# FFN seams of a fused transformer block: four residual-row buffers, reordered queues, down-weight low parts on GpSimd

## The chip, the core and the metric

The kernel runs on one NeuronCore of a Trainium2 chip. The metric is the device time of one execution in microseconds. TensorE (PE) multiplies, VectorE (DVE), ScalarE (ACT) and GpSimd (POOL) do the elementwise work, and SyncE (SP) issues most of the transfers between the chip's main memory and the on-chip memory; GpSimd issues the others. Each engine works through its own queue of instructions in order, and the queues meet only at semaphores.

## What is computed

The reference is one transformer block with T = 2048 tokens and 1024 features: three kinds of attention, a projection, a residual sum with a normalisation, and a convolutional gated feed-forward part. Only the last part is touched here:

```python
def conv_glu_ffn(h, w_up, conv_w, conv_b, w_down):
    u = h @ w_up                                  # 1024 -> 2 x 2816
    u = causal_depthwise_conv(u, conv_w, 3 taps) + conv_b
    a, b = jnp.split(u, 2, axis=-1)
    return (jax.nn.gelu(a, approximate=True) * b) @ w_down

    x = x + rmsnorm(mix, g_mix_post[l])
    f = conv_glu_ffn(rmsnorm(x, g_ffn_pre[l]), w_up[l], conv_w[l], conv_b[l], w_down[l])
    x = x + rmsnorm(f, g_ffn_post[l])
```

## The kernel before

Everything concerned lies in `mix_ffn`. Matrix products work on numbers split into a high and a low part: ScalarE copies the high part (a rounding), another engine subtracts it from the original to get the low part, and TensorE sums high x high, low x high and high x low, three matmuls for one.

**Front (16 row blocks t).** For each block of 128 tokens TensorE projects the attention's output; ScalarE takes roots, VectorE normalises, adds the residual and normalises again, TensorE transposes the result (`turn_h`), and ScalarE moves it out of the output banks (`take_h`, L2012). The sum x1 goes to main memory.

**Up steps (two halves of 1024 tokens, hf = 0 and 1, 22 steps each, numbered n = 0 to 43).** The up product is done as seven smaller products in the manner of Strassen (`PRODUCTS`, L1595). The weights' side needs sums S1 to S4 and high and low parts of A11, A12, A22, S1 to S4. GpSimd makes the sums and the low parts (`sums_a`, `sum_b`, `lower_a`, L1874 to L1906), ScalarE the high parts (`upper_a11`, `upper_a22`, `upper_s12`, `upper_s34`). The tokens' side has seven tiles B11, T3, B21, B22, T1, T2, T4, made once per half: VectorE sums them, ScalarE makes the high parts (`upper_b`, in the order `SPLIT_ORDER`) and VectorE the low parts (`lower_b`, L2247). The high part of B22 lies in the tile `norms`. For each step ScalarE and VectorE empty the output banks into u (`take_p1`, `take_c11`, `add_p6`, `add_p7`, `add_p5`, `take_c21`, `take_c12`), the three taps of the convolution follow, a gelu, and a product (`gate`), and the result goes to main memory as one of the 22 rows of g.

**Down quarters (q = 0 to 3, two for each half, 22 steps each; m = 0 to 43 counts through a half).** Each step loads a block of w_down and a block of g into one of six slots, ScalarE makes both high parts, VectorE both low parts (`split_down`, L2316, the second of its two instructions at L2322 for w), and TensorE runs 24 matmuls: six for each of four token tiles. The order is step by step, but for the last `LAST` = 2 steps, which go tile by tile so that tiles finish one after the other (`down`, L2486). A slot is loaded again when TensorE has done its step (`dn_done`). For each finished tile ScalarE sums squares (`squares`), GpSimd makes the reciprocal root (`statistics`, two small instructions), VectorE scales the banks (L2332, which also frees them, `f_taken`) and adds the residual row (L2336), and GpSimd stores the result (`store`, L1933).

**What orders the work around the change.** The residual rows x1 come back through two buffers, x2[0] and x2[1], which share their place with u. GpSimd's queue is written out by hand: `store(t)` waits for VectorE's sum, issues the store, then waits for it to land and loads row t + 2 into the same buffer; `statistics` of the next tile but one stand behind that:

```python
for t in range(t0, t0 + TILES):
    statistics(t)
    if t > t0:
        store(t - 1)
store(t0 + TILES - 1)
```

Between quarter 1 and step 22 (called NF in the code, the first of the second half) GpSimd's first sums and low parts of the new step stand between the statistics of quarter 1, and the first writers of u (`take_c11` at L2072, `add_p7` at L2265) wait for the stores of both buffers. B's tiles for the second half are made during quarter 1 (`SUM_AT`, `UPPER_AT`, `LOWER_AT`: at which m the sums, high and low parts stand), from rows that GpSimd loads back during quarter 0 (`load_rest`, eight loads, each behind two more down steps).

## Time and profile before

| | |
|---|---|
| Three runs | 3308.28, 3317.53 and 3315.11 us; median 3315.11 |
| Profiled execution | 3312.45 us; span of its trace 3310.7 us |
| TensorE busy | 3161.1 us, 95% of the span, 16306 matmuls |
| VectorE, ScalarE, GpSimd busy | 1799.1 us (54%), 1370.2 us (41%), 1052.8 us (32%) |
| Feed-forward part with its front | 1714 to 3310.7 us of the span |
| Up steps | 1932 to 2361 and 2607 to 3046 us |
| Down quarters 0 and 1; 2 and 3 | 2361 to 2607; 3046 to 3292 us |

Times in rows are microseconds from the span's start, the first number of a timeline row being the start and the second the duration. "L2510" is line 2510 of the kernel. In square brackets stands how long the engine had been idle before the instruction, and what ended that wait. A row with "x24" merges 24 instructions in sequence. Matmuls overlap a little, so TensorE's busy time is that of its queue, not of its peak rate. Names of tiles: w_small holds u and the residual rows, near the first half of the convolution's results, f_norms the high part of B22, kc_f one intermediate sum (e in the code), f_wt and f_raw the weights.

### The profile page before, as it was taken

The numbers are of one execution on the slowest core, as the hardware profiler recorded it, in microseconds if no ns is written. First come the engines' busy times: TensorE is split into PE (matmuls) and PEld (weight loads), VectorE is DVE, ScalarE is ACT, GpSimd is POOL, SyncE is SP. The second block draws the span as 40 slices with busy tenths as digits, with TensorE's granted clock in tenths as the row PEclk, the third lists the DMA queues.
The fourth block names the chain that finished last, engine by engine and source line by source line (L and its number), as shares of the span: only waits on it lengthen the run. The fifth ranks groups of instructions, "written<-read, shape, count | busy, mean of one in ns | idle before, by whom it ended". The sixth has DMA issues, their size and how long they took to land. (4 is left out here: it accounts for less than half of the span.)

```text
span 3310.7 us, 44372 instructions
## 1 busy us (share of the span) xinstructions
PE 3161.1 (95%) x16306; PEld 2559.8 (77%) x16306; DVE 1799.1 (54%) x3698; ACT 1370.2 (41%) x2510; POOL 1052.8 (32%) x724
## 2 busy tenths in 40 slices
PE   8999999998998989999989989999999899999997
PEld 6888888887776776666668868888887688888876
DVE  5111101103776877777764577777645387777342
ACT  5111111113766776666653444444434244434331
POOL 0111111010000004443120078888200498885010
PEclk9999999999999999999999999999999999999999
DMA  5344432227879863342134532222455322223452
GB/s 179 125 143 146 143 118 77 72 66 192 196 173 217 194 143 77 90 118 65 31 108 127 155 108 77 83 89 78 158 195 188 101 89 83 88 78 127 156 184 105
DMA packets 223095, 409.15 MB, mean 124 GB/s; under 512 B 93120, under 2 KB 124096, under 8 KB 210880
## 3 DMA queue, kind: packets, MB, share of 16 engines
q1 hardware_dynamic: 212736, 366.78, 37.2%
q0 software_dynamic: 10144, 39.53, 3.7%
q8 instruction: 132, 2.16, 0.3%
q14 instruction: 83, 0.68, 0.1%
HBM read 287.79 MB, written 126.84 MB: 125 GB/s over the span
## 5 line engine op out<-in xcount | busy, mean ns | idle before, releaser
L2510 PE MATMUL f_banks<-f_wt 128*128 128x512 f32 x1776 | 410.3, 391 | 9.1 <-DVE near L2332 9.1
L2510 PEld LDWEIGHTS f_banks<-f_wt 128*128 128x128 f32 x1776 | 335.1, 189 | 80.6 <-DVE near L2332 10.7
L504 PE MATMUL z_banks<-h_hi,z_w_hi 128*128 128x512 f32 x972 | 381.2, 392 | 0.0
L504 PE MATMUL z_banks<-h_hi,z_w_lo 128*128 128x512 f32 x972 | 378.4, 389 | 0.0
L1905 POOL TENSOR_TENSOR f_wt<-f_wt_f,f_wt 128x1024 fp32r<-128x1024 f32 x132 | 314.5, 2407 | 58.9 <-ACT f_wt L2031 57.9
L1385 ACT ACTIVATE w_small<-w_small,a_stats 128x128 f32<-128x128 f32 (+3 forms) x510 | 256.8, 517 | 107.6 <-DVE a_stats L1471 79.1
L328 POOL TENSOR_TENSOR z_w_lo<-z_w_raw,z_w_hi 128x1024 fp32r<-128x1024 f32 x33 | 78.8, 2387 | 644.7 <-ACT z_w_hi L271 644.7
L2481 PE MATMUL f_banks<-low,f_wt 128*128 128x512 f32 x704 | 274.8, 390 | 0.0
L422 DVE TENSOR_TENSOR st_lo<-z_banks,st_hi 128x512 fp32r<-128x512 f32 x76 | 52.4, 692 | 384.0 <-ACT st_hi L317 307.8
L317 ACT ACTIVATE st_hi<-z_banks 128x512 fp32r<-128x512 f32 (+1 forms) x100 | 59.8, 598 | 448.0 <-PE z_banks L504 324.9
L2308 DVE SCALAR_TENSOR_TENSOR near<-w_small,vk,near 128x1024 f32<-128x1024 f32 x88 | 231.2, 2627 | 1.7
L1471 DVE CUSTOM_DVE_ANT_0 w_small<-a_s_ps,near 128x128 f32<-128x128 f32 (+2 forms) x456 | 165.8, 392 | 106.0 <-PE a_s_ps L1271 85.0
L1315 PE MATMUL a_ot_ps<-a_turned_w,vs 128*64 128x256 f32 (+3 forms) x1452 | 220.9, 427 | 0.0
L1282 PE MATMUL a_t_ps<-idt,w_small 128*128 128x128 f32 x1092 | 215.4, 283 | 4.8 <-DVE a_turned_w L1374 2.6
L2481 PE MATMUL f_banks<-f_oo,f_wt 128*128 128x512 f32 x704 | 216.9, 389 | 0.6 <-ACT kc_f L2065 0.6
L504 PEld LDWEIGHTS z_banks<-h_hi,z_w_lo 128*128 128x128 f32 x972 | 182.6, 188 | 37.0
L504 PEld LDWEIGHTS z_banks<-h_hi,z_w_hi 128*128 128x128 f32 x972 | 182.7, 188 | 36.8
L1374 ACT ACTIVATE a_turned_w<-a_t_ps 128x512 f32<-128x512 f32 (+3 forms) x255 | 137.3, 546 | 157.2 <-PE a_t_ps L1282 157.2
L2308 DVE SCALAR_TENSOR_TENSOR w_small<-w_small,vk 128x1024 f32<-128x1024 f32 x88 | 160.7, 1826 | 62.0 <-ACT w_small L2091 62.0
L504 PE MATMUL z_banks<-h_lo,z_w_hi 128*128 128x512 f32 x488 | 190.0, 389 | 0.0
L504 PE MATMUL z_banks<-low,z_w_hi 128*128 128x512 f32 x484 | 188.7, 390 | 0.0
L2446 PE MATMUL f_banks<-f_wt,f_oo 128*128 128x512 f32 x768 | 179.3, 392 | 1.4 <-DVE f_wt L1868 1.4
(281 smaller groups left out, 6944.3 us busy)
## 6 DMA issues: line engine op xcount, KB each, us to landing
f_wt_f<-in_w_ffn SPq DMA_DIRECT2D x74, 512.0 KB, 4.0
low<-z_hi SPq DMA_DIRECT2D x48, 512.0 KB, 7.8
f_raw_f<-in_w_ffn SPq DMA_DIRECT2D x22, 1024.0 KB, 4.8
f_wt_f<-in_w_ffn SPq DMA_DIRECT2D x22, 1024.0 KB, 5.3
g_up<-near SPq DMA_DIRECT2D x44, 512.0 KB, 2.6
f_wt_f<-g_up SPq DMA_DIRECT2D x88, 256.0 KB, 4.3
z_hi<-st_hi SPq DMA_DIRECT2D x84, 256.0 KB, 2.7
z_lo<-st_lo SPq DMA_DIRECT2D x84, 256.0 KB, 3.3
```

The lines of the kernel that those rows point to most:

```text
L328: pool.tensor_tensor(w_lo[:, k], w_raw[:, k], w_hi[:, k].bitcast(F32), ALU.subtract).then_inc(wlo_done, 1)
L504: last = pe.matmul(banks[:, 4 * k + n, :], w[:, k, c, :], h[c][:, tok], start=(c == order[0] and q == 0), stop=(c == DC - 1 and q == 2))
L1282: ins = pe.transpose(t_ps[:, b % TB, i, :], weights(n)[:, x * P:(x + 1) * P], idt[:])
L1315: ins = pe.matmul(ot_ps[lines, at:at + count * P], values, rows, start=(x == mine[0]), stop=(x == mine[-1]), skip_group_check=True)
L1374: ins = eng.activation(out, src, ACT.Copy) if e == 0 else eng.tensor_copy(out, src)
L1385: act.activation(weights(n), weights(n), ACT.Exp, bias=negm[:, n % 32:n % 32 + 1], scale=-1.0, accum_out=total).then_inc(weighed, 1)
L1471: dve.tensor_tensor_reduce(weights(n)[:, a:z], s_ps[:, c % SB, 0:z - a], table[:, at + a:at + z], -0.125, floor, ALU.add, ALU.min, low).th ...
L1905: pool.tensor_tensor(a_lo(n, first, count), src, a_hi(n, first, count).bitcast(F32), ALU.subtract)\
L2308: dve.scalar_tensor_tensor(out=acc[b], in0=u[:, b, i:HALF + i], scalar=cw[:, b, i, j:j + 1], in1=acc[b], op0=ALU.mult, op1=ALU.add).then_i ...
L2446: last = pe.matmul(mix[:, k, n * 512:(n + 1) * 512], oo[:, k, part, c, :], w_part(w, c)[:, n, :], start=(c == 0 and i == 0), stop=(c == DC ...
L2481: last = pe.matmul(banks[:, 4 * (n % 2) + bank, :], w[:, c * P:(c + 1) * P], rows[:, c * 512:(c + 1) * 512], start=(first and c == 0 and x ...
L2510: last = pe.matmul(banks[:, 2 * t + n, :], g[:, tok], w[:, n, :], start=(d == 0 and x == 0), stop=(d == NF - 1 and x == 2))
```

## The change

The change does the following.

- The residual rows get four buffers: the two in the place of u and two in the tile `norms`. They are loaded four at a time, by GpSimd behind down step 3 (first four tiles of a half) and behind step 28 (next four). Each buffer has semaphores of its own.
- In GpSimd's queue the four statistics of a quarter stand together ahead of its stores. In quarters 0 and 2 the statistics stand ahead of the low part of step 25, the stores behind step 26. At the change of halves two stores stand ahead of the last two low parts of step NF and two behind them.
- The stores of the last four row blocks are issued by SyncE.
- The low parts of the down weights are made by GpSimd (`lower_w`) and no longer by VectorE. The eight `load_rest` stand behind the low parts of steps 4 to 11.
- The high and low part of B22 for the second half are made within step NF, after stores of buffers 2 and 3, not in quarter 1.
- In quarter 3 the last four steps go tile by tile, not the last two.
- In the front `take_h` stands at the end of ScalarE's work for a row block, and for the last one the high parts of A11, A22, S1 and S2 stand ahead of two high parts of B.

```diff
@@ -1585,7 +1585,7 @@
 NF = 22
-LAST = 2
+LAST = (2, 2, 2, 4)
 TILES = 4
@@ -1596,8 +1596,8 @@
 SUM_AT = {18: 0, 19: 1, 20: 2, 27: 3}
-UPPER_AT = {26: 0, 28: 1, 29: 2, 30: 3, 31: 4, 32: 5, 33: 6}
-LOWER_AT = {28: 0, 30: 1, 31: 2, 32: 3, 33: 4, 34: 5, 35: 6}
+UPPER_AT = {26: 0, 28: 1, 29: 2, 30: 3, 31: 4, 32: 5}
+LOWER_AT = {28: 0, 30: 1, 31: 2, 32: 3, 33: 4, 34: 5}
@@ -1628,7 +1628,7 @@
         y2, gp2 = acc
-        x2 = narrow[:, 0:2 * D].rearrange("p (k n) -> p k n", k=2)
+        x2 = (narrow[:, 0:D], narrow[:, D:2 * D], norms[:, 0, :], norms[:, 1, :])
         junk = narrow[:, 3 * D + 8:3 * D + 8 + D // 2].bitcast(BF16)
@@ -1742,10 +1742,11 @@
         gp_in = sem("gp_in")
-        r_in = [sem("r_in0"), sem("r_in1")]
+        r_in = [sem(f"r_in{i}") for i in range(TILES)]
         f_taken = sem("f_taken")
         out_done = sem("out_done")
-        stored = [sem("stored0"), sem("stored1")]
+        stored = [sem(f"stored{i}") for i in range(TILES)]
+        last_stored = sem("last_stored")
         blk = ctx.enter_context(nc.Block())
@@ -1860,6 +1861,10 @@
                     load_g(hf, m)
+            for t in range(NT - TILES, NT):
+                sp.wait_ge(out_done, t + 1)
+                sp.dma_start(out[t * P:(t + 1) * P, :], x2[t % TILES]).then_inc(last_stored, 16)
+            sp.wait_ge(last_stored, 16 * TILES)
@@ -1921,7 +1926,7 @@
             def load_x(t):
-                pool.dma_start(x2[:, t % 2, :], x1[t * P:(t + 1) * P, :]).then_inc(r_in[t % 2], 16)
+                pool.dma_start(x2[t % TILES], x1[t * P:(t + 1) * P, :]).then_inc(r_in[t % TILES], 16)
@@ -1930,12 +1935,14 @@
+            def lower_w(hf, m):
+                hi, lo, raw = down_w(hf, m)
+                pool.wait_ge(wdh_done, hf * STEPS + m + 1)
+                pool.tensor_tensor(lo, raw, hi.bitcast(F32), ALU.subtract).then_inc(wdl_done, 1)
+
             def store(t):
                 pool.wait_ge(out_done, t + 1)
-                pool.dma_start(out[t * P:(t + 1) * P, :], x2[:, t % 2, :]).then_inc(stored[t % 2], 16)
-                if t % 8 < 6:
-                    pool.wait_ge(stored[t % 2], 16 * (t // 2) + 16)
-                    load_x(t + 2)
+                pool.dma_start(out[t * P:(t + 1) * P, :], x2[t % TILES]).then_inc(stored[t % TILES], 16)
@@ -1944,44 +1951,51 @@
                     form(n)
-                if hf == 0:
-                    for k in range(2):
-                        pool.wait_ge(h_out[k], 128)
-                    pool.wait_ge(p_done, 7 * NF)
-                    for i in range(8):
-                        pool.wait_ge(dn_done, 2 * i + 1)
-                        load_rest(i)
-                    for k in range(2):
-                        pool.wait_ge(x1_out[k], 16 * (NT // 2))
-                pool.wait_ge(gt_done, n0 + NF)
-                pool.dma_start(gp2, g_ffn_post.partition_broadcast(P)).then_inc(gp_in, 16)
-                for t in range(8 * hf, 8 * hf + 2):
-                    load_x(t)
-                for q in range(2 * hf, 2 * hf + 2):
-                    t0 = q * TILES
-                    if q == 1:
-                        raw = raws[NF % 2]
-                        sums_a(NF)
-                        statistics(t0)
-                        lower_a(NF, A11, 2, raw[:, 0:2], 1)
-                        statistics(t0 + 1)
-                        sum_b(NF)
-                        lower_a(NF, S1, 2, None, 3)
-                        statistics(t0 + 2)
-                        lower_a(NF, S3, 2, None, 4)
-                        lower_a(NF, A22, 1, raw[:, 3:4], 2)
-                        store(t0)
-                        statistics(t0 + 3)
-                        for t in range(t0 + 1, t0 + TILES):
+                t0 = 2 * TILES * hf
+                for m in range(STEPS):
+                    if m == NF + 3:
+                        for t in range(t0, t0 + TILES):
+                            statistics(t)
+                    lower_w(hf, m)
+                    if m == 3:
+                        pool.wait_ge(gt_done, n0 + NF)
+                        pool.dma_start(gp2, g_ffn_post.partition_broadcast(P)).then_inc(gp_in, 16)
+                        for k in range(2):
+                            pool.wait_ge(x1_out[k], 16 * (NT // 2))
+                            pool.wait_ge(h_out[k], 128)
+                        for t in range(t0, t0 + TILES):
+                            load_x(t)
+                    if hf == 0 and 4 <= m < 12:
+                        load_rest(m - 4)
+                    if m == NF + 4:
+                        for t in range(t0, t0 + TILES):
                             store(t)
-                        continue
+                    if m == NF + 6:
+                        for t in range(t0, t0 + TILES):
+                            pool.wait_ge(stored[t % TILES], 16 * (2 * hf + 1))
+                            load_x(t + TILES)
+                t0 += TILES
+                if hf:
                     for t in range(t0, t0 + TILES):
                         statistics(t)
-                        if t > t0:
-                            store(t - 1)
-                    store(t0 + TILES - 1)
-            for k in range(2):
-                pool.wait_ge(stored[k], 16 * (NT // 2))
+                    continue
+                raw = raws[NF % 2]
+                sums_a(NF)
+                statistics(t0)
+                lower_a(NF, A11, 2, raw[:, 0:2], 1)
+                statistics(t0 + 1)
+                sum_b(NF)
+                lower_a(NF, S1, 2, None, 3)
+                for t in range(t0 + 2, t0 + TILES):
+                    statistics(t)
+                for t in range(t0, t0 + 2):
+                    store(t)
+                lower_a(NF, S3, 2, None, 4)
+                lower_a(NF, A22, 1, raw[:, 3:4], 2)
+                for t in range(t0 + 2, t0 + TILES):
+                    store(t)
+            for i in range(TILES):
+                pool.wait_ge(stored[i], 16 * (NT // TILES - 1))
@@ -2069,7 +2083,7 @@
                 elif n == NF:
-                    act.wait_ge(stored[0], 16 * TILES)
+                    act.wait_ge(stored[0], 32)
                 if n:
@@ -2127,18 +2141,18 @@
                 root_x1(t - 1)
-                take_h(t - 1)
                 if t == 11:
...
                 if t == NT - 1:
-                    upper_b(0, 2)
-                    upper_b(0, 3)
                     upper_a11(0)
...
                     upper_s12(0)
+                    upper_b(0, 2)
+                    upper_b(0, 3)
                     upper_s34(0)
+                take_h(t - 1)
             root_mix(NT - 1)
@@ -2173,6 +2187,10 @@
                     take_c11(n)
+                    if n == NF:
+                        for i in (2, 3):
+                            act.wait_ge(stored[i], 32)
+                        upper_b(1, 6)
                     if last:
@@ -2262,7 +2280,7 @@
                 elif n == NF:
-                    dve.wait_ge(stored[1], 16 * TILES)
+                    dve.wait_ge(stored[1], 32)
                 if n:
@@ -2317,12 +2335,9 @@
                 dve.tensor_tensor(lo, raw, hi.bitcast(F32), ALU.subtract).then_inc(gdl_done, 1)
-                hi, lo, raw = down_w(hf, m)
-                dve.wait_ge(wdh_done, hf * STEPS + m + 1)
-                dve.tensor_tensor(lo, raw, hi.bitcast(F32), ALU.subtract).then_inc(wdl_done, 1)
             def finish(t):
-                i, k = t % TILES, t % 2
+                i = t % TILES
                 if t % (2 * TILES) == 0:
@@ -2332,8 +2347,8 @@
                 dve.wait_ge(f_taken, t + 1)
-                dve.wait_ge(r_in[k], 16 * (t // 2) + 16)
-                dve.tensor_tensor(x2[:, k, :], y2, x2[:, k, :], ALU.add).then_inc(out_done, 1)
+                dve.wait_ge(r_in[i], 16 * (t // TILES) + 16)
+                dve.tensor_tensor(x2[i], y2, x2[i], ALU.add).then_inc(out_done, 1)
@@ -2377,8 +2392,8 @@
                     add_p7(n)
-                    if n == 0:
-                        lower_b(0, 6)
+                    if n % NF == 0:
+                        lower_b(hf, 6)
                     add_p5(n)
@@ -2488,8 +2503,8 @@
                         [(d, t) for d in range(2) for t in range(TILES)]
-                order = early + [(d, t) for d in range(2, NF - LAST) for t in range(TILES)] + \
-                    [(d, t) for t in range(TILES) for d in range(NF - LAST, NF)]
+                order = early + [(d, t) for d in range(2, NF - LAST[q]) for t in range(TILES)] + \
+                    [(d, t) for t in range(TILES) for d in range(NF - LAST[q], NF)]
                 final = {d: t for d, t in order}
```

## Rows read from the trace of the kernel before

**Rows 1.** TensorE's waits over the span: line waited, releaser, total us, times, longest

```profile
PE f_banks L2481 <- DVE w_small L2271: 20.7, 4, 15.7
...
PE f_banks L2481 <- POOL f_wt L1905: 9.9, 2, 9.6
PE f_banks L2510 <- DVE near L2332: 9.1, 4, 3.3
```

**Rows 2.** Busy us (instructions) of PE, PEld, DVE, ACT, POOL; clock; DMA share; GB/s

```profile
1922.19:1937.30 15.11, 5.51 (x13) 4.34 (x14) 6.30 (x5) 11.18 (x11) 9.32 (x4) 0.66 0.33 105
2361.00:2470.00 109.00, 109.00 (x483) 90.25 (x482) 53.05 (x55) 38.81 (x48) 5.83 (x11) 1.00 0.64 212
2607.00:2645.00 38.00, 22.04 (x89) 17.50 (x89) 13.06 (x11) 9.24 (x13) 22.56 (x20) 0.82 0.34 111
```

**Rows 3.** Timelines of three engines around the first up product

```profile
1916.75 0.29 ACT L2001 ACTIVATE near<-near 128x1 f32<-128x1 f32 x1
1926.71 1.56 ACT L2031 ACTIVATE f_wt<-f_raw_f 128x1024 fp32r<-128x1024 f32 x2
1937.30 0.60 ACT L2065 ACTIVATE kc_f<-f_banks 128x512 f32<-128x512 f32 x1
...
1918.51 2.27 POOL L1891 TENSOR_TENSOR f_wt_f<-f_wt_f,f_raw_f 128x512 f32<-128x512 f32 x1
...
1931.79 1.22 PE L2481 MATMUL f_banks<-vs,f_wt 128*128 128x512 f32 x2 [9.63 <-POOL f_wt L1905]
```

**Rows 4.** Timeline of the change from quarter 0 to quarter 1

```profile
2481.19 1.02 ACT L2114 ACTIVATE w_small<-f_banks 128x1024 bf16<-128x1024 f32 x1 [1.60 <-PE f_banks L2510]
...
2485.12 5.74 PE L2510 MATMUL f_banks<-f_wt 128*128 128x512 f32 x24 [1.25 <-DVE near L2332]
...
2491.26 0.53 POOL L1924 DMA_DIRECT2D w_small<-x  x1 [6.94 <-DMA out<-w_small]
...
2494.05 15.24 PE L2510 MATMUL f_banks<-f_wt 128*128 128x512 f32 x60 [3.19 <-DVE near L2332]
```

**Rows 5.** Timeline of the change of halves

```profile
2606.75 3.43 POOL L1905 TENSOR_TENSOR f_wt<-f_wt_f,f_wt 128x1024 fp32r<-128x1024 f32 x1
...
2622.08 0.54 POOL L1924 DMA_DIRECT2D w_small<-x  x1 [6.81 <-DMA out<-w_small]
...
2637.07 1.19 PE L2481 MATMUL f_banks<-f_xt,f_wt 128*128 128x512 f32 x2 [15.66 <-DVE w_small L2271]
...
2641.39 0.62 PE L2481 MATMUL f_banks<-f_norms,f_wt 128*128 128x512 f32 x2
```

**Rows 6.** Timeline of the tail: first tile and last tile of quarter 3

```profile
3283.91 1.02 ACT L2114 ACTIVATE w_small<-f_banks 128x1024 bf16<-128x1024 f32 x1 [18.96 <-PE f_banks L2510]
...
3287.29 1.23 DVE L2336 TENSOR_TENSOR w_small<-near,w_small 128x1024 f32<-128x1024 f32 x1
...
3292.06 1.02 ACT L2114 ACTIVATE w_small<-f_banks 128x1024 bf16<-128x1024 f32 x1 [1.60 <-PE f_banks L2510]
...
3302.89 0.54 POOL L1935 DMA_DIRECT2D out<-w_small  x1 [3.14 <-DVE w_small L2336]
```

**Rows 7.** DMA issues: KB each, median us to landing; then GpSimd's stores alone

```profile
x<-f_xt_f SPq DMA_DIRECT2D x16, 512.0 KB, 3.0
...
out<-w_small POOLq DMA_DIRECT2D x16, 512.0 KB, 3.6
...
DMA to landing us min/median/max: 2.9/3.6/8.4
```

**Rows 8.** Lines by form: ns min/median/max, first and last start in us, forms

```profile
L2322 DVE TENSOR_TENSOR f_wt<-f_wt_f,f_wt x74: 1217/1220/1223, 2352.2 to 3265.6; 128x1024 fp32r<-128x1024 f32 x74
...
L1905 POOL TENSOR_TENSOR f_wt<-f_wt_f,f_wt x132: 1282/2409/4231, 1933.1 to 3024.8; 128x1024 fp32r<-128x1024 f32 x110, 128x512 fp32r<-128x512 f32 x22
...
L2250 DVE TENSOR_TENSOR low<-low_f,f_oo x4: 2283/2290/3379, 1925.0 to 2526.9; 128x2048 fp32r<-128x2048 f32 x4
...
L2028 ACT ACTIVATE f_norms<-low_f x2: 1904/1908/1912, 1946.9 to 2525.0; 128x2048 fp32r<-128x2048 f32 x2
```


## The prediction, made before the changed kernel ran

> **What bounds the kernel now.** I first read who TensorE waited for, summed over the span [rows 1]. The three groups named there are the feed-forward part's only long waits: 20.7 us for VectorE's sums of L2271 (one of 15.7), 9.9 us for GpSimd's low parts of L1905 (one of 9.6) and 9.1 us in four waits for L2332, which empties the output banks. Then a table of stages [rows 2]: in the middle of a down quarter TensorE is busy 109.0 of 109 us, with 483 matmuls, so 0.226 us for one; around the change of halves it works 22.0 of 38 us at a mean granted clock of 0.82. So the feed-forward part is bound by matmuls, and time can only come from its seams: the front, two quarter changes, the change of halves, and the tail behind the last matmul. The timelines of these five places give the terms. The sum goes against the profiled execution, 3312.45 us (span 3310.7 and 1.75 around it); the median of three runs, 3315.11, lies 2.7 above it.
>
> **Front.** TensorE waits 9.63 us for the first up product [rows 3]. ScalarE had ended its root at 1917.04, GpSimd its three sums at 1920.78, but A11's high part came at 1926.71, behind the transposed rows (take_h) and two high parts of B. Moved ahead, A11 runs at 1917.1 and GpSimd's low part, 2.41 us [rows 8], follows its sums at once: ready at about 1923.2, where TensorE's start says 1931.7. That is 8.5 us for product 0, but product 2 also needs take_p1, which ran at 1937.30. ScalarE's work from take_h to there was 11.18 us [rows 2]; without the 1.56 that now lie before 1920.8 (the pair at 1926.71), 9.6 us remain, so take_p1 runs at about 1930.4, 6.9 us earlier. Behind that the chain to product 5 (store of row block 15, its transposition, B's fifth and sixth parts) moves as a whole. take_h, put later at t=11 and 13 too, is one high part of B late there, 1.90 us [rows 8], under a projection of 48 matmuls, 10.8 us. Bounds: 4.5 (GpSimd and VectorE slow each other) and 8.5. I take **6.5**, a little under the take_p1 estimate, for that slowing.
>
> **Quarter changes.** Statistics stood behind stores and loads in GpSimd's queue. At 2491.26 it had idled 6.94 us for a store to land before it could load the next residual row and only then count the fourth tile, whose squares had begun at 2481.19 [rows 4]. TensorE stopped 1.25 us for tile 2 and 3.19 us for tile 3, and the next 60 matmuls took 15.24 us where 60 at 0.226 and the last one's tail are 13.7: 1.5 us. With four buffers loaded beforehand, the fourth count ends at about 2483.5 and L2332 at 2485.4; tile 2 is free at 2482.7. TensorE, not having stopped, asks for tile 2 at 2483.9 and for tile 3 at 2489.3. Both waits go: 5.9 us. The same pattern stands once more, 684.5 us later; its waits are the rest of the 9.1 (4.7), and with the slow matmuls 6.2. Sum 12.1; below it 9 (tile 2's margin is just 1.2 us), above it 13. I take **12**.
>
> **Change of halves.** Here u, which the first up step writes, shares its place with rows 0 and 1 of the buffers; TensorE stood 15.66 us before product 5 until all stores had landed [rows 5]. GpSimd ended the second low part at 2610.18. Now two statistics (some 0.8 each) and the stores of tiles 0 and 1 (0.54 each) follow, issued by about 2613; with 5 us of landing the sums of L2271 are bound by product 3's end (2618.7: product 4 ended at 2621.4, where the stop began, and has 12 matmuls), so product 5 starts at 2621.4 without a stop and ends at 2624.1. **The wait that takes its place** is behind product 6: rows 2 and 3 lie in the tile of B22's high part, which therefore moves past ScalarE's take_c11, behind stores 2 and 3. These go out behind two more low parts (2.41 and 1.28, up to 1 more each beside VectorE), at about 2618 and 2618.6, together with a weight load of 1 MB, released by the same low parts; the first store met such a load before, and GpSimd idled 6.81 us for it until 2622.08. So: landed 2625 to 2627, high part 1.90, low part on VectorE 2.29 to 3.38 [rows 8], then L2276 (under 1 us), queued behind it: product 6 starts at 2630 to 2633 where it was 2641.39. A slow clock after the stop costs about what it cost before: product 5 took 4.3 us (2637.07 to 2641.39) for 2.7 of work. Queued behind the two waits are ScalarE's last high parts of step NF+1 and its tap, and VectorE's L2276 and L2280; they move with product 6, whose consumers they are. Bounds: 4 (stores landing at 8.4, the longest in [rows 7], and slow low parts) and 12. I take **9**.
>
> **Tail.** A tile alone takes 4.61 us from its squares (3283.91) to the end of its sum (3288.52) [rows 6]. The last tile's squares began at 3292.06, but its store went out at 3302.89, held by loads behind stores. Without them the sum ends at 3296.7. Four late steps (LAST) put 5.4 us between the tiles where 2.7 lay, more than the 4.61, so nothing queues. SyncE, idle then, issues at once, and its stores land in 3.0 us against 3.6 [rows 7]: 3302.89 less 3296.7, and up to 0.6. Bounds 5 and 8; I take **6.5**. TensorE now uses the last four steps' parts within its first tile; the last load goes out when step 15 is done, two steps and three quarters of a tile's 5.4 us before its use, 15 us; a landing of 8.4, a high part of 1 and a low one of 2.41 still fit.
>
> **Edits that I cost at nothing.** The 88 low parts of w: VectorE saves 1.22 us each, GpSimd pays 2.41 (at most 4.23) [rows 8], both under the 24 matmuls of a step, 5.4 us. In the second quarter VectorE adds 0.69 and often 2.29: one after the other 5.39, just covered, and loads run several steps ahead; without that cover each step would cost what it exceeds 5.4. Eight rest loads and five others now stand between low parts; at step 3 five issues of 0.53 hold step 4's part for 2.7 us, and TensorE comes to it four steps, 21.7 us, into the quarter. Four stores behind step 26 (0.54 each, once tile 3's sum is made, near 2487) and four loads behind step 28, waiting up to 8.4 us, hold step 29 until about 2500; seven steps of the new quarter lie before its use, 2519. SyncE has nothing queued behind its last stores.
>
> Sum: 6.5 + 12 + 9 + 6.5 = 34; 3312.45 - 34 = 3278.
>
> **A rule against the move.** Beside VectorE, low parts of 2.41 grew to 4.23 us, and VectorE's 2.29 to 3.38 [rows 8]: the two hold each other up. The Trainium skill (Perfetto Trace Analysis, Optimizing Scalar/DVE Operations) says that moving work between VectorE and GpSimd may not help, since they share a read port. The rows agree that the two collide. By the rows the sum stands, since the seams' work lies beside idle time; by the rule half of what the seams give at the front and the quarters would go (rival 2).
>
> **Rivals.**
> (1) *The new wait at product 6 eats the gain of the halves.* For it: two stores and a 1 MB load meet there. Against it: even landing at 8.4 us leaves 4 us. With 0 to 4 us there, 3283 to 3287. Chance 0.12.
> (2) *VectorE and GpSimd serialize at the quarter changes or at the front*, so that tile 2's 1.2 us margin is lost and counts come late: half of 18.5 us goes, 3287. For it: the longest rows of L1905 and L2250 [rows 8]. Against it: GpSimd makes no low part while it counts. Chance 0.07. This is where the rule of that page of the Trainium skill would bite.
> (3) *Slower: GpSimd paces the down quarters.* Price: at 6.0 us a step, 88 times 0.6 is 53 us, 3331. It decides from 5.8 us a step, where 88 times 0.4 cancels 34. Against it: the longest row, 4.23, and a 0.69 beside it come to 4.9. Chance 0.03.
> (4) *No change:* an overlooked wait at a seam (SyncE's loads of raw weights behind al_done, say) takes back what the others give, 3305 to 3320. Against it: five separate places would have to fail. Chance 0.03.
>
> **How the numbers follow.** The forecast has 0.75: 3266 to 3284 by the bounds (of the terms' extremes, 22.5 to 41.5, not all at once; 3 us for the runs' spread). With (1), (2) and the lower half of luck the range is 3267 to 3292. 0.3% of the median, 9.9 us, is about what a measurement can tell: faster takes the forecast, (1) and (2), 0.94; same 0.03; slower 0.03.
>
> **What would show it.** Right: no wait for L2332; the wait of L2481 for L1905 at the front near 2 to 3 us; the stop at product 5 gone, and one of 6 to 9 us before product 6 (f_norms) that ends on VectorE's L2250; the span ending some 12 us behind the last tile's squares, not 18.6. Wrong: idle of TensorE inside the quarters ended by GpSimd's low part of w (rival 3), or a stop at product 6 over 12 us (rival 1).

## The result, and the profile after

| | before | after |
|---|---|---|
| Median of four runs (lowest to highest), us | 3314.92 (3308.28 to 3317.53) | 3275.45 (3274.96 to 3277.10) |
| Profiled execution, its span | 3312.45, 3310.7 | 3275.86, 3274.1 |

The ratio of the times is 0.9885, interval 0.9868 to 0.9902: faster by 1.15%. Profiled run against profiled run the gain is 36.6 us (3275.86 us), where the prediction had 34 (3278 us).

Where it came from is read by cutting both spans at the same five events. The start is a wait of 0.71 us that the projection has for VectorE in both traces (1722.12 before, 1721.28 after); up to there nothing was changed, and the 0.84 between them is no part of the result.

| stretch, from the event above | before | after | gain | predicted |
|---|---|---|---|---|
| to product 5 of the first up step (1949.77; 1944.18) | 227.65 | 222.90 | 4.75 | 6.5 (front) |
| to the first matmul of quarter 0 (2361.31; 2356.78) | 411.54 | 412.60 | -1.06 | 0 |
| to GpSimd's first sum of step NF (2596.49; 2585.57) | 235.18 | 228.79 | 6.39 | 5.9 to 6 (quarter change) |
| to the first matmul of quarter 2 (3045.67; 3025.57) | 449.18 | 440.00 | 9.18 | 9 (halves) |
| to the squares of the last tile (3292.06; 3265.12) | 246.39 | 239.55 | 6.84 | 6 to 6.2 (quarter change) |
| to the span's end (3310.7; 3274.1) | 18.64 | 8.98 | 9.66 | 6.5 (tail) |

**TensorE's waits in the feed-forward part**, answering [rows 1] (line waited, releaser, total us, times, longest):

```profile
PE f_banks L2496 <- DVE w_small L2294: 6.5, 1, 6.5
PE f_banks L2496 <- DVE w_small L2289: 4.8, 3, 3.3
PE f_banks L2496 <- POOL f_wt L1910: 3.9, 3, 2.5
```

L2496 is the up product's matmul (L2481 before), L1910 the low part on GpSimd (L1905), L2289 and L2294 are `add_p7` and `add_p5` (L2271 and L2276). The wait of 15.7 us before product 5 has gone, one of 6.5 before product 6 is new, the front's 9.6 is now 2.5 at the longest, and the scaling of the banks (L2332 before, L2347 now) releases no wait of TensorE at all.

**Windows**, answering [rows 2] (busy us and instructions of PE, PEld, DVE, ACT, POOL; clock; DMA share; GB/s). The first is quarters 0 and 1 with their change, but for the last 11 us of quarter 1 (its matmuls end at 2596.3), the second the whole of quarters 2 and 3, the third the window of [rows 2] at the change of halves:

```profile
2357.00:2585.00 228.00, 228.00 (x1007) 188.81 (x1006) 144.11 (x67) 82.84 (x100) 121.21 (x71) 1.00 0.58 200
3026.00:3265.00 239.00, 239.00 (x1055) 197.70 (x1053) 130.23 (x63) 75.25 (x100) 116.03 (x69) 1.00 0.49 169
2607.00:2645.00 38.00, 30.81 (x126) 24.74 (x125) 23.93 (x21) 13.77 (x14) 34.55 (x18) 0.91 0.26 95
```

Through both pairs of quarters TensorE never stops: 228.00 of 228 us and 239.00 of 239. In the third window it works 30.8 us where it worked 22.0; the seam lies 10.9 us earlier now, and in a window moved by that it is 30.5.

**Front**, answering [rows 3] (start, duration, engine, line; in brackets the idle time before and what ended it):

```profile
1922.34 0.74 PE L2496 MATMUL f_banks<-vs,f_wt 128*128 128x512 f32 x2 [1.03 <-POOL f_wt L1910]
...
1923.68 8.60 POOL L1910 TENSOR_TENSOR f_wt<-f_wt_f,f_wt 128x1024 fp32r<-128x1024 f32 x2
...
1925.61 4.43 DVE L2268 TENSOR_TENSOR k_hi<-k_hi_f,f_ot 128x2048 fp32r<-128x2048 f32 x1
...
1927.54 0.29 ACT L2015 ACTIVATE near<-near 128x1 f32<-128x1 f32 x1
...
1927.94 0.73 PE L2496 MATMUL f_banks<-f_spare,f_wt 128*128 128x512 f32 x2 [2.54 <-POOL f_wt L1910]
...
1929.54 0.57 ACT L2079 ACTIVATE kc_f<-f_banks 128x512 f32<-128x512 f32 x1
...
1929.96 0.15 DVE L2236 RECIPROCAL near<-near 128x1 f32<-128x1 f32 x1
...
1944.18 0.70 PE L2496 MATMUL f_banks<-f_xt,f_wt 128*128 128x512 f32 x2 [0.79 <-DVE w_small L2289]
```

Counted from the events 1722.12 and 1721.28, product 0 came 8.6 us earlier (1931.79 became 1922.34), `take_p1` 6.9 (1937.30 became 1929.54), product 5 only 4.75. On the way a low part of B on VectorE took 4.43 us, where 2.28 is the undisturbed duration, while GpSimd needed 8.60 for two low parts of 2.41. Behind it in VectorE's queue stood the reciprocal with which the chain to product 5 goes on: ScalarE's root for it had ended at 1927.83 (1927.54 and 0.29), and it ran at 1929.96, 2.1 us late. Before, it ran as soon as the root had ended (1935.38):

```profile
1935.42 0.16 DVE L2218 RECIPROCAL near<-near 128x1 f32<-128x1 f32 x1 [5.88 <-ACT near L2001]
```

The next low part of B took 3.38 us in both traces (it starts at 1938.85 before, at 1933.29 after), so it costs the new order nothing.

**Quarter change** 0 to 1, answering [rows 4]: the last squares and the last scaling of quarter 0.

```profile
2476.65 1.02 ACT L2128 ACTIVATE w_small<-f_banks 128x1024 bf16<-128x1024 f32 x1 [1.60 <-PE f_banks L2525]
...
2479.56 1.28 DVE L2347 SCALAR_TENSOR_TENSOR near<-f_banks,vk,w_small 128x1024 f32<-128x1024 f32 x1
```

The fourth tile's banks are free 4.2 us after its squares began (2480.84 less 2476.65). Before, its squares began at 2481.19 and TensorE got the banks at 2494.05.

**Change of halves**, answering [rows 5], three engines and the two products:

```profile
2601.53 5.45 DVE L2351 TENSOR_TENSOR f_norms_f<-near,f_norms_f 128x1024 f32<-128x1024 f32 x1
2602.23 2.41 POOL L1910 TENSOR_TENSOR f_wt<-f_wt_f,f_wt 128x1024 fp32r<-128x1024 f32 x1
2604.59 1.30 POOL L1910 TENSOR_TENSOR f_wt<-f_raw_f,f_wt 128x512 fp32r<-128x512 f32 x1
...
2609.93 0.53 POOL L1945 DMA_DIRECT2D out<-f_norms_f  x1 [2.08 <-DVE f_norms_f L2351]
...
2611.20 0.70 PE L2496 MATMUL f_banks<-f_xt,f_wt 128*128 128x512 f32 x2 [0.66 <-DVE w_small L2289]
...
2614.28 1.06 ACT L2045 ACTIVATE f_wt<-f_wt_f 128x1024 fp32r<-128x1024 f32 x1 [13.32 <-POOL f_wt_f L1896]
...
2615.72 1.90 ACT L2042 ACTIVATE f_norms<-low_f 128x2048 fp32r<-128x2048 f32 x1
...
2617.66 2.29 DVE L2268 TENSOR_TENSOR low<-low_f,f_norms 128x2048 fp32r<-128x2048 f32 x1 [6.60 <-ACT f_norms L2042]
...
2620.69 1.19 PE L2496 MATMUL f_banks<-f_norms,f_wt 128*128 128x512 f32 x2 [6.53 <-DVE w_small L2294]
```

Product 5 hardly waits (0.66 us); product 6, the one that reads B22 (f_norms), stops for 6.53. The sum of tile 6 on VectorE, an instruction of 1.22 us, took 5.45: its row starts 0.7 us before GpSimd's next low part, while GpSimd issues two stores, and it ended only after two low parts.

**Tail**, answering [rows 6, 7]: last squares, SyncE's last two stores, the last sum; then how long SyncE's last store took to land:

```profile
3265.12 1.02 ACT L2128 ACTIVATE w_small<-f_banks 128x1024 bf16<-128x1024 f32 x1 [4.32 <-PE f_banks L2525]
...
3264.32 5.77 SPq L1866 DMA_DIRECT2D out<-f_norms_f  x2
...
3268.51 1.23 DVE L2351 TENSOR_TENSOR f_norms_f<-near,f_norms_f 128x1024 f32<-128x1024 f32 x1
```

```profile
DMA to landing us min/median/max: 2.6/2.6/2.6
```

**Low parts of w on GpSimd**, answering [rows 8] (ns min/median/max, first and last start), and under it the busy line of the page (us, share of the span, instructions):

```profile
L1941 POOL TENSOR_TENSOR f_wt<-f_wt_f,f_wt x74: 2386/2401/3131, 2346.3 to 3237.8; 128x1024 fp32r<-128x1024 f32 x74
```

```profile
PE 3156.0 (96%) x16306; PEld 2556.7 (78%) x16306; DVE 1857.5 (57%) x3610; ACT 1369.9 (42%) x2510; POOL 1271.5 (39%) x808
```

VectorE has 88 instructions fewer, 107 us at 1.22 each, and yet it is busy 58 us longer than before (1799.1). The low parts of g, which stayed on VectorE and took 0.69 us each before, show where the time lies:

```profile
L2337 DVE TENSOR_TENSOR f_wt<-f_wt_f,f_wt x88: 676/2470/11590, 2346.9 to 3238.3; 128x512 fp32r<-128x512 f32 x88
```

### The profile page after: what moved, and what is told of

Same layout as the page of the kernel before. It is cut to its first block and busy times, and to the rows that moved or that the text cites. A ratio compares the mean times of both kernels' runs of the same rounds, so it can differ in the third digit from the quotient of the medians.

```text
span 3274.1 us, 44376 instructions
## 1 busy us (share of the span) xinstructions
PE 3156.0 (96%) x16306; PEld 2556.7 (78%) x16306; DVE 1857.5 (57%) x3610; ACT 1369.9 (42%) x2510; POOL 1271.5 (39%) x808
## 5 line engine op out<-in xcount | busy, mean ns | idle before, releaser
L1910 POOL TENSOR_TENSOR f_wt<-f_wt_f,f_wt 128x1024 fp32r<-128x1024 f32 x132 | 320.2, 2449 | 60.2 <-ACT f_wt L2045 59.4
L2337 DVE TENSOR_TENSOR f_wt<-f_wt_f,f_wt 128x512 fp32r<-128x512 f32 x88 | 210.7, 2406 | 155.7 <-ACT f_wt L2118 155.4
L2496 PE MATMUL f_banks<-low,f_wt 128*128 128x512 f32 x704 | 274.6, 390 | 0.0
L1941 POOL TENSOR_TENSOR f_wt<-f_wt_f,f_wt 128x1024 fp32r<-128x1024 f32 x74 | 182.5, 2470 | 171.6 <-ACT f_wt L2115 171.4
L2496 PE MATMUL f_banks<-f_oo,f_wt 128*128 128x512 f32 x704 | 217.1, 389 | 2.1 <-issue 1.5
```

What stands on the lines that cost most here:

```text
L1910: pool.tensor_tensor(a_lo(n, first, count), src, a_hi(n, first, count).bitcast(F32), ALU.subtract)\
L1941: pool.tensor_tensor(lo, raw, hi.bitcast(F32), ALU.subtract).then_inc(wdl_done, 1)
L2337: dve.tensor_tensor(lo, raw, hi.bitcast(F32), ALU.subtract).then_inc(gdl_done, 1)
L2496: last = pe.matmul(banks[:, 4 * (n % 2) + bank, :], w[:, c * P:(c + 1) * P], rows[:, c * 512:(c + 1) * 512], start=(first and c == 0 and x ...
```

## The experiments

All start from the changed kernel. Beside the time stands what a row shows; the part before the feed-forward moved by up to 6 us between runs (its event lay from 1720.3 to 1726.1), so each reading below is a length within a stage. Stretches that an experiment leaves alone came out alike within 0.1 us in the quarters, 0.7 in the front, 0.8 in the change of halves with the up steps behind it and 0.5 in the tail, but only within 2.8 in the first up steps.

**Who issues the last stores, and who waits for them.** Two kernels: the last four stores by GpSimd, interleaved with its statistics, and GpSimd the engine that waits for them at the end; and the same stores with SyncE waiting.

```diff
-            for t in range(NT - TILES, NT):      # SyncE
-                sp.wait_ge(out_done, t + 1)
-                sp.dma_start(out[t * P:(t + 1) * P, :], x2[t % TILES]).then_inc(last_stored, 16)
-            sp.wait_ge(last_stored, 16 * TILES)
+                        if t > t0:               # GpSimd, after statistics(t)
+                            store(t - 1)
+                    store(t0 + TILES - 1)
...
+                pool.wait_ge(stored[i], 16 * (NT // TILES))    # last_by_gpsimd
+                sp.wait_ge(stored[i], 16 * (NT // TILES))      # last_gpsimd_sync_waits
```

> The changed kernel, but GpSimd issues the last four stores and waits for them, as before the change. From the last tile's squares to the end of the span the changed kernel took 9.0 us, the kernel before 18.6. Theory A (a last store that GpSimd issues costs some 3 us at the program's end beyond its landing): 11.8 to 12.5 us there, about 3278.5 us in all. Rival (the tail's gain is all from the buffers and the four late steps, SyncE's issue is worth at most 0.6 us): 9.0 to 9.6 us, 3275 to 3276 in all.

> As the run in which GpSimd issues the last four stores, but SyncE waits for their landing and GpSimd for nothing. If the 3 us of theory A come with the store itself: again 11.8 to 12.5 us from the last squares to the end, about 3278.5. If they come from GpSimd's being the engine that waits and wakes last: 9.0 to 9.8 us, 3275 to 3276.

Measured 3281.40 us (3280.75 to 3282.05, ratio 0.9905, 0.9891 to 0.992) and 3279.72 (3277.98 to 3279.98, ratio 0.9899, 0.9884 to 0.9914). From the last squares to the span's end: 13.57 us (3266.63 to 3280.2) and 11.07 (3267.13 to 3278.2), against 8.98. The timeline of the first kernel's last sum and store, and that store's time to land:

```profile
3270.01 1.23 DVE L2350 TENSOR_TENSOR f_norms_f<-near,f_norms_f 128x1024 f32<-128x1024 f32 x1
3271.54 0.53 POOL L1941 DMA_DIRECT2D out<-f_norms_f  x1 [2.32 <-DVE f_norms_f L2350]
```

```profile
DMA to landing us min/median/max: 3.7/3.7/3.7
```

The first came out above what either theory had, and the second fell between its two. GpSimd issues 0.3 us behind the sum (SyncE at once), and that store landed after 3.7 us, in the second kernel after 2.9, SyncE's after 2.6. The largest part lies behind the landing: the span ends 5.0 us after it where GpSimd issues and waits (3271.54 and 3.7 make 3275.2), 3.3 where GpSimd issues and SyncE waits (3272.04, 2.9, end 3278.2), 1.7 where SyncE does both (issue 3269.8, 2.6, end 3274.1). Before it was 4.9 (3302.89, 2.9, end 3310.7), with GpSimd doing both. So about 3.2 us of the tail's 9.66 is the end of the program becoming shorter when its last transfer isn't GpSimd's, and both roles count.

The traces show why. GpSimd's queue ends with an instruction named DRAIN, which the trace puts on line 1613. There are three of them, and the first is the long one: in the rows below its duration (ns) is the third number and its start (us) the fourth. They are of the kernel before, the changed one, and the two of this experiment:

```profile
L1613 POOLq DRAIN  x3: 34/155/3482, 3306.0 to 3310.4; - x3
...
L1613 POOLq DRAIN  x3: 34/235/3499, 3266.8 to 3273.8; - x3
...
L1613 POOLq DRAIN  x3: 34/176/3482, 3275.5 to 3279.9; - x3
...
L1613 POOLq DRAIN  x3: 34/182/4666, 3272.0 to 3277.9; - x3
```

It takes 3.5 us in the changed kernel too, but there it starts at 3266.8, with GpSimd's last count, and ends 2.0 us before the last landing. Where GpSimd waits for the landing, the 3.5 us begin only then; where it issues the last store and does not wait, the instruction starts at once, takes 4.7 us and ends 1.8 us behind the landing. Neither theory had it.

**Two late steps in quarter 3.**

```diff
-LAST = (2, 2, 2, 4)
+LAST = (2, 2, 2, 2)
```

> The changed kernel with the last two steps of quarter 3 going tile by tile, not four. Tiles are then 2.7 us apart and VectorE needs 2.5 us for each. Theory: VectorE just keeps pace, 9.3 to 10.2 us from the last squares to the end, 3275.5 to 3276.7 in all. Rival (the tiles queue at VectorE and GpSimd as they did before): over 11 us, 3277.5 or more.

Measured 3277.73 us (3273.44 to 3280.93); from the last squares, at 3265.53, to the end 9.77 us. The four late steps are worth 0.8 us: the last sum ends 5.39 us behind those squares, not 4.62. The times alone, which overlap with the changed kernel's, couldn't tell it.

**Statistics behind stores again, four buffers kept; and the reverse.** The first kernel puts each store of quarters 0 and 2 between the statistics, as before. The second keeps the statistics ahead but loads rows 2 and 3 only behind stores 0 and 1, as two buffers would force it.

```diff
                         for t in range(t0, t0 + TILES):     # stats_behind
                             statistics(t)
+                            if t > t0:
+                                store(t - 1)
+                        store(t0 + TILES - 1)
...
-                        for t in range(t0, t0 + TILES):     # two_at_a_time
+                        for t in range(t0, t0 + 2):
                             load_x(t)
...
+                            pool.wait_ge(stored[t % TILES], 16 * (2 * hf + 1))
+                            load_x(t + 2)
```

> The changed kernel with statistics and stores of quarters 0 and 2 interleaved again (each tile's store behind the next tile's statistics, no loads between them). Theory: the buffers took the wait away, not the order: no wait of TensorE at either quarter change, 3275 to 3276.5 in all. Rival (the order is needed): TensorE waits 1 to 3 us for the scaling of tile 2 or 3 at each change, with slow matmuls behind it, 3278 to 3284.

> Residual rows 2 and 3 of quarters 0 and 2 are loaded only behind the stores of rows 0 and 1, as two buffers would force it; the statistics keep their place ahead of the stores. Theory (having the rows in buffers beforehand took the waits away): VectorE's sum of tile 2 waits for its row, about 3.6 us for a store and 3 for a load after the first sum, and the scaling of tile 3 stands behind it, so TensorE stops 3 to 6 us for tile 3 at each of the two quarter changes, none for tile 2. Rival (the order of the statistics is enough): no TensorE wait for the scaling of the banks at either change.

Measured 3277.53 us (3274.84 to 3278.42) for the first, above the expected times by its earlier parts (from the event to the span's end 1552.6, the changed kernel 1552.8), with no wait of TensorE at either quarter change; and 3298.19 us (one run) for the second. Its waits of TensorE, and its timeline at the change from quarter 0 to 1:

```profile
PE f_banks L2530 <- DVE near L2352: 16.3, 2, 8.2
```

```profile
2483.57 1.17 POOL L1945 DMA_DIRECT2D out<-w_small  x2
...
2490.55 1.23 DVE L2356 TENSOR_TENSOR f_norms_f<-near,f_norms_f 128x1024 f32<-128x1024 f32 x1 [12.15 <-DMA f_norms_f<-x]
...
2493.21 16.24 PE L2530 MATMUL f_banks<-f_wt 128*128 128x512 f32 x60 [8.23 <-DVE near L2352]
```

VectorE stood 12.15 us for a residual row, tile 3's scaling was queued behind it, and TensorE stopped 8.2 and 8.1 us; more than the 3 to 6 expected, because the stores stood behind two low parts in this order and went out at 2483.57, where the first sum had ended near 2473.4. So the quarter changes are the buffers' gain: with rows loaded ahead, the order of the statistics isn't needed (first kernel). Without them it gave nothing in this placement; how it does with the stores directly behind the statistics wasn't run.

**Low parts of w back on VectorE.**

```diff
-                pool.wait_ge(wdh_done, hf * STEPS + m + 1)
-                pool.tensor_tensor(lo, raw, hi.bitcast(F32), ALU.subtract).then_inc(wdl_done, 1)
+                dve.wait_ge(wdh_done, hf * STEPS + m + 1)
+                dve.tensor_tensor(lo, raw, hi.bitcast(F32), ALU.subtract).then_inc(wdl_done, 1)
```

> The changed kernel with the low parts of the down weights made by VectorE again; GpSimd waits for each of them in the same places, so that its loads and stores keep their order and pace. Theory: the move gives and costs nothing, no new wait of TensorE, 3274 to 3277. Rival 1 (VectorE becomes late at the quarter changes, where tile 2 had about 1 us to spare): TensorE waits 0.5 to 2 us at each change, 3276.5 to 3281. Rival 2 (GpSimd and VectorE held each other up, so that the move cost time): 3272 or less.

Measured 3277.11 us (3276.67 to 3278.61, ratio 0.9892, 0.9878 to 0.9907); no new wait, and the stretch from quarter 0 to GpSimd's first sum of step NF takes 228.85 us against 228.79. From the event to the span's end it is 2.1 us shorter (1550.7; 1552.8), but 1.8 of that lies in the first up steps, which vary as much where nothing in them was changed. Its busy line:

```profile
PE 3157.9 (96%) x16306; PEld 2559.4 (78%) x16306; DVE 1799.3 (55%) x3698; ACT 1370.6 (42%) x2510; POOL 1052.9 (32%) x720
```

The move is worth nothing that these runs can tell, and the two busy lines tell why it couldn't have been a relief: with the parts on GpSimd, VectorE is busy 1857.5 us, so the remaining instructions gained 165 us of time (58 and the 107 taken away). Of these 151 lie in the 88 low parts of g, 0.69 us each in this kernel and 2.47 at the median beside GpSimd's low parts of w. One of GpSimd's ran from 3062.82 to 3065.22; VectorE's of 2.48 us started at 3063.29 and ended at 3065.77, 0.55 behind it. It waited inside the instruction.

**The front's old order.**

```diff
-                    upper_a11(0)
-                    upper_a22(0)
-                    upper_s12(0)
                     upper_b(0, 2)
                     upper_b(0, 3)
+                    upper_a11(0)
+                    upper_a22(0)
+                    upper_s12(0)
                     upper_s34(0)
-                take_h(t - 1)          # to its old place, behind root_x1(t - 1)
```

> The changed kernel with ScalarE's order of the front undone. Theory: product 5 of step 0 starts 5.6 us later again (1949.8, where the changed kernel had 1944.2), TensorE's wait for the first low part of A11 is 9 to 10 us again, 3280 to 3281.5 in all. Rival (most of the front's gain came from elsewhere): less than 2.5 us, under 3278.

Measured 3279.48 us (3278.91 to 3281.28, ratio 0.99, 0.9885 to 0.9914). Products 0 and 5 in its timeline:

```profile
1932.78 1.22 PE L2496 MATMUL f_banks<-vs,f_wt 128*128 128x512 f32 x2 [9.64 <-POOL f_wt L1910]
1950.75 0.70 PE L2496 MATMUL f_banks<-f_xt,f_wt 128*128 128x512 f32 x2 [0.77 <-DVE w_small L2289]
```

The wait of 9.64 is back, and product 5 comes 4.70 us later in its stage (1950.75 less 1723.15 is 227.60, against 222.90), not the 5.6 expected, which held the 0.84 ahead of the change. The reorder on ScalarE is all of the front's gain.

**The new stop at product 6.** Three kernels: B22's high part ahead of the high parts that wait for GpSimd; that, with the four middle stores by SyncE and GpSimd waiting for VectorE's last sum before its last low part; that, and a tap ahead of one more high part.

```diff
                     take_p1(n)                                # b22_early
+                    if n == NF:
+                        for i in (2, 3):
+                            act.wait_ge(stored[i], 32)
+                        upper_b(1, 6)
                     if last:
                         split_down(hf, 0)
                     else:
                         upper_a22(n + 1)
...
+                    for t in range(TILES, 2 * TILES):         # halves_sync
+                        sp.wait_ge(out_done, t + 1)
+                        sp.dma_start(out[t * P:(t + 1) * P, :], x2[t % TILES]).then_inc(mid_stored[t % TILES], 16)
...
                 lower_a(NF, S3, 2, None, 4)
+                pool.wait_ge(out_done, t0 + TILES)
                 lower_a(NF, A22, 1, raw[:, 3:4], 2)
...
+                    if n == NF:                               # halves_tap
+                        last_tap(n, 1, tap_b)
                     ...
                         upper_s34(n + 1)
```

> The changed kernel with the high part of B22 for the second half ahead of ScalarE's A22, S1 and S2 of step NF+1 and of take_c11. In the changed kernel product 6 of step NF starts 9.5 us after product 5, with a stop of 6.5 us. Theory: the high part waited for ScalarE's queue (S1 and S2's sums, which GpSimd makes behind its last store), not for the landing: product 6 starts 6.5 to 7.5 us after product 5, 3272.5 to 3274 in all. Rival (the landing of the last store is the bound): 9 to 9.5 us, 3275 to 3276.

Measured 3276.67 us (3275.72 to 3281.44, ratio 0.9893, 0.9878 to 0.9908). Its timeline at the change of halves:

```profile
2614.30 1.91 ACT L2042 ACTIVATE f_norms<-low_f 128x2048 fp32r<-128x2048 f32 x1 [13.30 <-DMA out<-f_norms_f]
2614.76 2.34 POOL L1910 TENSOR_TENSOR f_wt<-f_wt_f,f_wt 128x1024 fp32r<-128x1024 f32 x1
...
2616.24 4.23 DVE L2268 TENSOR_TENSOR low<-low_f,f_norms 128x2048 fp32r<-128x2048 f32 x1 [4.64 <-ACT f_norms L2042]
...
2621.22 1.19 PE L2496 MATMUL f_banks<-f_norms,f_wt 128*128 128x512 f32 x2 [6.51 <-DVE w_small L2294]
```

The high part came 2.0 us earlier (with product 5 at 2611.75 instead of 2611.20 it began at 2614.30 instead of 2615.72), and the stop stayed 6.51: the low part on VectorE now fell beside GpSimd's and took 4.23 us instead of 2.29. The rival's number came (product 6 9.5 us behind product 5), and the landing did release the high part here; that the low part would grow by as much as was won neither theory had.

> As the run with B22's high part moved ahead, and SyncE issues the stores of tiles 4 to 7; GpSimd makes the low part of S3 behind its statistics, waits for VectorE's last sum, and makes A22's. Theory: VectorE's sum of tile 6, which took 5.45 us beside GpSimd's low parts, takes at most 3.2 us, the last store goes out about 2.5 us earlier and lands in 3, and product 6 starts 4 to 6 us earlier than in the changed kernel (3.5 to 5.5 us after product 5's start): 3269 to 3272 in all. Rival (the sum is held up as long by the one low part left, or A22's late low part stops product 5): within 2 us of the run with B22's high part alone.

Measured 3274.11 us (3272.59 to 3276.46, ratio 0.9883, 0.9867 to 0.99). The same stretch:

```profile
2601.54 3.00 DVE L2352 TENSOR_TENSOR f_norms_f<-near,f_norms_f 128x1024 f32<-128x1024 f32 x1
...
2609.95 1.92 ACT L2043 ACTIVATE f_norms<-low_f 128x2048 fp32r<-128x2048 f32 x1 [9.51 <-DMA out<-f_norms_f]
...
2615.22 1.19 PE L2497 MATMUL f_banks<-f_norms,f_wt 128*128 128x512 f32 x2 [1.98 <-DVE w_small L2295]
...
2635.95 1.19 PE L2497 MATMUL f_banks<-f_xt,f_wt 128*128 128x512 f32 x2 [2.54 <-DVE w_small L2290]
```

The sum of tile 6 took 3.00 us, and product 6 starts 5.5 us earlier (2615.22; 2620.69), its stop 1.98 instead of 6.53, all as the theory had it; the time, 3269 to 3272, did not follow. Most of the gain is given back: product 5 of the next step now stops for 2.54, and the stage to quarter 2 is only 1.8 us shorter (438.22 against 440.00). Which part SyncE's stores have in it and which GpSimd's wait, this kernel doesn't separate.

> The version with the middle stores on SyncE, and in step NF ScalarE's first tap of the second half of the channels ahead of its high parts of S3 and S4 of the next step. Theory (the second stop of that version, 2.54 us at product 5 of step NF+1, comes from a tap that stood behind a high part whose sum GpSimd had late): the tap starts about 1.5 us earlier, the stop shrinks to 1 to 1.5 us, the span is 1 to 2 us shorter than with the middle stores on SyncE alone, 3271 to 3274 us. Rival (VectorE's taps are slowed by GpSimd, whatever the start): the stop stays over 2 us.

Measured 3275.39 us (3271.27 to 3276.57, ratio 0.9883, 0.9867 to 0.99). The tap, VectorE's first tap and the next step's product 5:

```profile
2618.41 1.24 ACT L2106 ACTIVATE w_small<-w_small,vk 128x1024 f32<-128x1024 f32 x1 [3.50 <-DVE w_small L2302]
...
2619.69 2.88 DVE L2330 SCALAR_TENSOR_TENSOR w_small<-w_small,vk 128x1024 f32<-128x1024 f32 x1 [1.37 <-ACT w_small L2106]
...
2636.95 1.19 PE L2500 MATMUL f_banks<-f_xt,f_wt 128*128 128x512 f32 x2 [2.54 <-DVE w_small L2293]
```

The tap on ScalarE began 1.5 us earlier, counted from product 6 (2.18 us behind it, not 3.71), and VectorE's first tap, an instruction of 1.37 us in the kernel before this one, took 2.88. It ended as far behind product 6 as in the kernel before this one, 6.34 us, and the stop stayed at 2.54 to the hundredth. The rival holds: VectorE's tap is held beside GpSimd's low parts, whatever its start. The intervals of both kernels and of the changed one cover each other, so none of them is a proven improvement on it.

## Why the prediction was right, and where its terms were off

**The sum held** (34 against 36.6), and so did the ground: matmuls bound the part, and all the time came from the five seams. But 0.84 of the 36.6 lie ahead of the change, and the closeness of the rest, 35.8 to 34, is partly luck: the front and the first up steps gave 2.8 us less than forecast, the quarter changes and the tail 4.4 more. Of the signs named beforehand, no wait for the scaling, the front's wait of 2 to 3 us and the stop before product 6 came; the stop's row names `add_p5`, queued behind the low part of B22, and the span ended 9 us behind the last squares, not 12. The range as stated starts 1 us above the forecast's own lower end; the result lies in both.

**Front: 6.5 predicted, 4.75 measured**, near the lower bound of 4.5, which stood for the collision of VectorE and GpSimd. Product 0 (8.5; 8.6) and `take_p1` (6.9; 6.9) came as worked out. The step that failed is "the chain to product 5 moves as a whole": the earlier weights put GpSimd's low parts beside VectorE's low part of B of 4.43 us, and the reciprocal behind it ran 2.1 us late. A further 1.06 went in the first up steps. Both traces stop 3.3 us at product 5 of step 1; behind it this window stands in the changed kernel, then this one in the kernel before; in each the next window is at 1.00 again:

```profile
1966.00:1974.00 8.00, 6.25 (x16) 4.93 (x17) 5.24 (x5) 1.06 (x1) 7.86 (x4) 0.57 0.16 66
```

```profile
1974.00:1978.00 4.00, 4.00 (x13) 3.11 (x12) 2.59 (x2) 0.80 (x1) 4.00 (x2) 0.58 0.18 72
```

After the same stop the granted clock is near the lower of its two levels, 1.2 GHz (a mean of 0.57 of 2.4 GHz), from 1967.75 to about 1974; before, it was so (0.58) for about 4 us from 1974. What decides how long wasn't tried; with nothing in it changed, the stretch of the second row of the table took 411.54 us in the kernel with the front's old order and 410.06 in the one that makes B22's high part early, against 412.60.

**Quarter changes: 12 predicted, 13.2 measured** (6.39 and 6.84), 0.2 above the upper bound of 13. All four waits went and none took their place; tile 2's margin of 1.2 us was enough. That the buffers did it, the kernel with the stores between the statistics shows. Where the last 1.1 us came from isn't shown.

**Halves: 9 predicted, 9.18 measured**, the right size by a partly different chain, so in part by luck. The stop at product 5 went and one of 6.53 stands before product 6, as the prediction had it (6 to 9). But it was not a late landing beside a weight load of 1 MB: the last store, issued at 2609.93, landed after 3.8 us, where the prediction had 6.4 to 8.4. What filled the time was the sum of 5.45 us ahead of stores 2 and 3, and GpSimd's sums behind them, for which ScalarE's queue stood 13.32 us before it came to B22. Rival 1 (the new wait eats the gain) did not come.

**Tail: 6.5 predicted, 9.66 measured**, outside the bounds of 5 to 8. The sum's end came as worked out, 4.62 us behind the squares (4.61), the issue came 6.15 earlier behind them (10.83, now 4.68; predicted 6.2), the landing saved 0.3 of "up to 0.6". The mis-sized term is what follows the landing: the prediction took it as unchanged, and it went from 4.9 to 1.7 us, since GpSimd's last 3.5 us no longer stand behind the landing.

**Costs taken as nothing.** The 88 low parts of w cost 2.40 us each (at most 3.39) and no wait of TensorE; neither did the rest loads or the late stores. What the prediction priced too low beside them is VectorE's low part of g, at 0.69 us: it took 2.47 at the median and once 11.59, and still no wait of TensorE followed. Rival 3 (GpSimd paces the quarters) has no trace: it was busy 121 of 228 us. Rival 2 is half right: VectorE and GpSimd do hold each other up, and it took some 2.1 us at the front (6.9 at `take_p1`, 4.75 at product 5), but nothing at the quarter changes. The rule of the Trainium skill weighed there (Perfetto Trace Analysis, Optimizing Scalar/DVE Operations), that such moves may not help, agrees with the experiment on this part: taking 107 us of work off VectorE lengthened its busy time and moved no wait. The rule doesn't reach the seams, whose gain lay in idle time.

**What remains** is the stop of 6.5 us at product 6. SyncE's stores and GpSimd's wait together remove two thirds of it and get 1.8 us; 2.5 us of what they win goes into a new stop in the step behind, where VectorE is held beside GpSimd.

## What to carry to other kernels

When a small count or scale at a seam stands behind a transfer, look for the buffer that forces that order: here rows loaded beforehand took the whole wait, and the new order with late loads made it worse. Give the last store of a kernel, and the wait for it, to SyncE, so that GpSimd's own end of 3.5 to 4.7 us runs out before the last landing. And where VectorE and GpSimd work side by side on two-input instructions, price each by the slower rows of the trace, not the median, as soon as one is on the chain that sets the end; a busy share that counts such waiting is no measure of work.

## What the runs showed of the hardware

- **The end of the program behind the last landing** took 4.9 and 5.0 us with GpSimd issuing the last store and waiting for it, 3.3 with GpSimd issuing and SyncE waiting, 1.7 with SyncE doing both. GpSimd's closing DRAIN took 3.48 to 3.50 us in the kernel before, the changed one and the one with GpSimd waiting, and 4.67 right behind the issue of a store; what differs is whether it lies ahead of the landing.
- **VectorE's instruction can wait for more than one of GpSimd's.** The sum of 1.22 us took 5.45: with its own 1.22 subtracted it stood 4.2 us, longer than one low part of 2.41, and its row starts ahead of both. The longest low part of g, 11.59 us for 0.69, ended 0.6 us behind four of GpSimd's low parts in a row (3040.25 to 3049.71). The Trainium skill (SBUF — State Buffer, Who interferes with whom) says that a VectorE instruction with two inputs in SBUF contends with a GpSimd instruction that reads SBUF, that the lock is exclusive, and that issue order decides who blocks. The rows agree that one side is blocked: in these two cases GpSimd's low parts kept their 2.4 us (1.3 at half size), and VectorE ended its own time or less behind the last of them; at the front GpSimd was held too, 8.60 us for two. The rows don't show that starting first is enough.
- **The clock after a stop of 3.3 us** in front of the same product was granted at 0.57 to 0.58 for about 4 us in one trace and 6 in the other.
